# Rows of the first 128 tokens in four runs, and later places for some of the choosing

## The edit

The 256 rows of the first half are gathered and worked on in four runs where there were two: dots of picks 0 to 79 (heads 0 to 4), additions of picks 0 to 39, dots of picks 80 to 127, additions of picks 40 to 127. The second half keeps its two runs. `ROWS` lists the order, `AT` a row's place in it. Gelu and weights are done once for each run of dots. For part 2, `rank_keys` stays at dot 8, `rank_pairs` moves from dot 20 to addition 4, and `name_rows` from dot 32 to addition 11; its scratch space moves as well. Parts 3, 4 and 5 are chosen at additions 50, 72 and 94 (before: 8, 34, 60), part 6 at dot 40 of the second half (before: addition 86 of the first).

```diff
@@ -254,9 +254,12 @@
 
 
 PARTS = ((0, 0, 2), (0, 2, 5), (0, 5, 8), (1, 0, 2), (1, 2, 4), (1, 4, 6), (1, 6, 8))
-FIRST_OF = {256 * c + 16 * h0: part for part, (c, h0, h1) in enumerate(PARTS)}
-SOFT_AT = {24: 3, 49: 4, 74: 5, 99: 6}
-CHOSEN_AT = {8: 3, 34: 4, 60: 5, 86: 6}
+SPANS = ((0, 0, 0, 80), (0, 1, 0, 40), (0, 0, 80, 128), (0, 1, 40, 128), (1, 0, 0, 128), (1, 1, 0, 128))
+ROWS = [(c, up, k) for c, up, k0, k1 in SPANS for k in range(k0, k1)]
+AT = {row: n for n, row in enumerate(ROWS)}
+FIRST_OF = {AT[c, 0, 16 * h0]: part for part, (c, h0, h1) in enumerate(PARTS)}
+SOFT_AT = {(0, 14): 2, (0, 69): 3, (0, 89): 4, (0, 114): 5}
+CHOSEN_AT = {(0, 1, 50): 3, (0, 1, 72): 4, (0, 1, 94): 5, (1, 0, 40): 6}
 BY_PE = range(4, PICKS, 5)
 EACH = len(BY_PE)
 
@@ -264,8 +267,8 @@
 def _released():
 
     out, dve, pe = [], 0, 0
-    for n in range(4 * PICKS):
-        if n // PICKS % 2 and n % PICKS in BY_PE:
+    for c, up, k in ROWS:
+        if up and k in BY_PE:
             pe += 1
             out.append(("used_p", pe))
         else:
@@ -275,6 +278,7 @@
 
 
 RELEASED = _released()
+WEIGHED = {(0, 0): 1, (0, 40): 2, (1, 0): 3}
 SLOT = [n % 2 if n < FIRST else (n - FIRST + 2) % SLOTS for n in range(4 * PICKS)]
 USES = [SLOT[:n + 1].count(SLOT[n]) for n in range(4 * PICKS)]
 BEFORE_IT = [max((m for m in range(n) if SLOT[m] == SLOT[n]), default=None) for n in range(4 * PICKS)]
@@ -508,6 +512,11 @@
         def modcol(v, n=DC, j=0):
 
             return mod[:, v * DC + j:v * DC + j + n]
+
+        def released(c, up, k):
+
+            name, count = RELEASED[AT[c, up, k]]
+            return S[name], count
 
         def wait_freed(engine, group):
 
@@ -1183,7 +1192,7 @@
                 if c:
                     pe.wait_ge(S["xout"], 4)
                 for i, k in enumerate(BY_PE):
-                    n = (2 * c + 1) * PICKS + k
+                    n = AT[c, 1, k]
                     pe.wait_ge(S["diag"], c * EACH + i + 1)
                     pe.wait_ge(S[f"gat{SLOT[n]}"], 16 * USES[n])
                     for b in range(4):
@@ -1623,19 +1632,25 @@
                 g = gsm_t[:, 128 * c + 16 * h0:128 * c + 16 * h1]
                 A(g, g, ACT.Exp).then_inc(S["gg"], 1)
 
-            for part in range(3):
+            for part in range(2):
                 soften(part)
-            for c in range(2):
-                act.wait_ge(S["used"], c * (2 * PICKS - EACH) + PICKS)
-                A(dots_t[:, c * P:(c + 1) * P], dots_t[:, c * P:(c + 1) * P], ACT.Gelu).then_inc(S["gel"], 1)
-                act.wait_ge(S["wgt"], c + 1)
-                for i, k in enumerate(BY_PE):
-                    if c == 0 and k in SOFT_AT:
-                        soften(SOFT_AT[k])
-                    if c * EACH + i >= 2:
-                        act.wait_ge(S["used_p"], c * EACH + i - 1)
-                    A(mix[:, i % 2, 0:P], ident, ACT.Identity,
-                      scale=dots_t[:, c * PICKS + k:c * PICKS + k + 1]).then_inc(S["diag"], 1)
+            for c, up, k0, k1 in SPANS:
+                if not up:
+                    if c == 1:
+                        soften(6)
+                    act.wait_ge(*released(c, 0, k1 - 1))
+                    A(dots_t[:, c * P + k0:c * P + k1], dots_t[:, c * P + k0:c * P + k1], ACT.Gelu).then_inc(S["gel"], 1)
+                    continue
+                act.wait_ge(S["wgt"], WEIGHED[c, k0])
+                for k in BY_PE:
+                    if k0 <= k < k1:
+                        i = c * EACH + BY_PE.index(k)
+                        if (c, k) in SOFT_AT:
+                            soften(SOFT_AT[c, k])
+                        if i >= 2:
+                            act.wait_ge(S["used_p"], i - 1)
+                        A(mix[:, i % EACH % 2, 0:P], ident, ACT.Identity,
+                          scale=dots_t[:, c * PICKS + k:c * PICKS + k + 1]).then_inc(S["diag"], 1)
 
 
         @block.gpsimd
@@ -1722,7 +1737,7 @@
                 load_a(q)
 
             for n in range(4 * PICKS):
-                c, up, k = n // (2 * PICKS), n // PICKS % 2, n % PICKS
+                c, up, k = ROWS[n]
                 slot, table, pick = SLOT[n], a["up"] if up else a["down"], c * PICKS + k
                 if n in FIRST_OF:
                     pool.wait_ge(S["eix"], 1 + FIRST_OF[n])
@@ -2510,7 +2525,8 @@
                 sh = [P, n, 16, 16]
                 tf = top_f[:, us, :].rearrange("p (u h) k -> p u h k", h=2)
                 at = 2048 * c + 256 * h0
-                hot = flat(acts[:, 16:32, :])[:, at:at + 256 * n].rearrange("p (u k a) -> p u k a", u=n, k=16)
+                room = flat(a_acc[:, 0:2, :])[:, 768:] if part == 2 else flat(acts[:, 16:32, :])[:, at:]
+                hot = room[:, 0:256 * n].rearrange("p (u k a) -> p u k a", u=n, k=16)
                 for x, (op, arg) in enumerate(((ALU.logical_shift_right, 4), (ALU.bitwise_and, 15))):
                     whole, part_f, out = dec[x][:, vs, :], dec[2 + x][:, vs, :], dec[4 + x][:, vs, :]
                     link(TS(whole.bitcast(I32), pick[:, vs, :].bitcast(I32), arg, None, op))
@@ -2534,7 +2550,7 @@
 
             def dot(c, k):
 
-                n, at = 2 * c * PICKS + k, c * PICKS + k
+                n, at = AT[c, 0, k], c * PICKS + k
                 dve.wait_ge(S[f"gat{SLOT[n]}"], 16 * USES[n])
                 V.tensor_tensor_reduce(gslot[SLOT[n]], gslot[SLOT[n]], hf[c], 1.0, 0.0, ALU.mult, ALU.add,
                                        dots_t[:, at:at + 1]).then_inc(S["used"], 1)
@@ -2575,44 +2591,52 @@
                             link.wait()
                             ins.then_inc(S["xout"], 1)
 
-            for c in range(2):
-                for k in range(6 if c == 0 else 0, PICKS):
-                    if c == 1 and k == 16:
+            def weigh(c, k0, k1):
+
+                cc = slice(c * P + k0, c * P + k1)
+                dve.wait_ge(S["gel"], WEIGHED[c, 40 if (c, k0) == (0, 80) else 0])
+                TT(dots_t[:, cc], dots_t[:, cc], gsm_t[:, cc], ALU.mult).then_inc(S["wgt"], 1)
+                dve.wait_ge(S["wgt"], WEIGHED[c, 40 if (c, k0) == (0, 80) else 0])
+
+            def add_row(c, k):
+
+                n, at = AT[c, 1, k], c * PICKS + k
+                slot, weight = gslot[SLOT[n]], dots_t[:, at:at + 1]
+                dve.wait_ge(S[f"gat{SLOT[n]}"], 16 * USES[n])
+                if k == 0:
+                    TS(p_acc[c], slot, weight, None, ALU.mult).then_inc(S["used"], 1)
+                else:
+                    dve.wait_ge(S["used"], RELEASED[n][1] - 1)
+                    STT(p_acc[c], slot, weight, p_acc[c], ALU.mult, ALU.add).then_inc(S["used"], 1)
+
+            for c, up, k0, k1 in SPANS:
+                for k in range(6 if (c, up, k0) == (0, 0, 0) else k0, k1):
+                    if (c, up, k) == (1, 0, 16):
                         finish(0)
-                    if c == 0 and k == 8:
+                    if (c, up, k) == (0, 0, 8):
                         rank_keys(2)
-                    if c == 0 and k == 20:
+                    if (c, up, k) == (0, 1, 4):
                         rank_pairs(2)
-                    if c == 0 and k == 32:
+                    if (c, up, k) == (0, 1, 11):
                         name_rows(2)
-                    if c == 0 and k == 44:
-                        for part in range(3):
+                    if (c, up, k) in CHOSEN_AT:
+                        choose(CHOSEN_AT[c, up, k])
+                    if (c, up, k) == (0, 0, 60):
+                        for part in range(2):
                             normalise(part)
-                    dot(c, k)
-                if c:
-                    for part in range(3, 7):
+                    if not up:
+                        dot(c, k)
+                    elif k not in BY_PE:
+                        add_row(c, k)
+                if not up:
+                    for part in {(0, 80): (2,), (1, 0): (3, 4, 5, 6)}.get((c, k0), ()):
                         normalise(part)
-                cc = slice(c * P, c * P + P)
-                dve.wait_ge(S["gel"], 1 + c)
-                TT(dots_t[:, cc], dots_t[:, cc], gsm_t[:, cc], ALU.mult).then_inc(S["wgt"], 1)
-                dve.wait_ge(S["wgt"], 1 + c)
-                for k in range(PICKS):
-                    n, at = (2 * c + 1) * PICKS + k, c * PICKS + k
-                    if c == 0 and k in CHOSEN_AT:
-                        choose(CHOSEN_AT[k])
-                    if k in BY_PE:
-                        continue
-                    slot, weight = gslot[SLOT[n]], dots_t[:, at:at + 1]
-                    dve.wait_ge(S[f"gat{SLOT[n]}"], 16 * USES[n])
-                    if k == 0:
-                        TS(p_acc[c], slot, weight, None, ALU.mult).then_inc(S["used"], 1)
-                    else:
-                        dve.wait_ge(S["used"], RELEASED[n][1] - 1)
-                        STT(p_acc[c], slot, weight, p_acc[c], ALU.mult, ALU.add).then_inc(S["used"], 1)
```

(10 more changed lines are left out.)

## The program it belongs to

```python
v1, i1 = lax.top_k(s[:, :, 0], PEER_TOPK)
v2, i2 = lax.top_k(s[:, :, 1], PEER_TOPK)
cand = (v1[..., :, None] + v2[..., None, :]).reshape(T, PEER_HEADS, PEER_TOPK * PEER_TOPK)
cidx = (i1[..., :, None] * PEER_KEYS + i2[..., None, :]).reshape(T, PEER_HEADS, PEER_TOPK * PEER_TOPK)
vals, pick = lax.top_k(cand, PEER_TOPK)
eidx = jnp.take_along_axis(cidx, pick, axis=-1)
g = jax.nn.softmax(vals, axis=-1)
...
def chunk(args):                      # 128 tokens at a time
    x_c, e_c, g_c = args
    act = jax.nn.gelu(jnp.einsum('td,thkd->thk', x_c, down[e_c]), approximate=False) * g_c
    return jnp.einsum('thk,thkd->td', act, up[e_c])
```

## The kernel as it stood

| what | value |
|---|---|
| median of 3 runs | 3499.49 us (3492.52, 3499.49, 3504.14) |
| span of the profiled execution, first to last instruction | 3494.1 us |
| VectorE busy | 2875.2 us (82%) |
| TensorE busy | 2382.4 us (68%) |
| GpSimd busy | 1259.2 us (36%) |
| DMA moved | 1069.00 MB, mean 306 GB/s |

### Profiler output for the unedited kernel

How to read it: one execution, slowest core, us unless ns; L and a number is a source line. 1 busy time by engine, 2 the same in 40 slices (tenths; PEclk the granted TensorE clock), 3 DMA queues, 4 the chain that set the end, 5 groups by cost and what they waited for, 6 DMA issues and landing times.

```text
span 3494.1 us, 38094 instructions
## 1 busy us (share of the span) xinstructions
PE 2382.4 (68%) x14750; PEld 2035.6 (58%) x14750; DVE 2875.2 (82%) x3467; ACT 1009.5 (29%) x1529; POOL 1259.2 (36%) x975
## 2 busy tenths in 40 slices
PE   8869999989899999999989899300044430003444
PEld 7859999988788888888989779200011110001111
DVE  7698867867886886887777857899999999998777
ACT  1404433434644544453565545100000000000000
POOL 6351101101110110110000000468866788887663
PEclk7779999989999999999999999655567665556777
DMA  9517968868796996896454245899999999999998
GB/s 362 211 25 284 343 241 297 328 242 286 263 324 242 325 326 240 316 324 210 157 170 133 83 159 188 326 383 427 427 427 427 407 427 425 427 427 427 427 427 346
DMA packets 223692, 1069.00 MB, mean 306 GB/s; under 512 B 24344, under 2 KB 30488, under 8 KB 157592
## 3 DMA queue, kind: packets, MB, share of 16 engines
q0 software_dynamic: 119808, 704.70, 50.6%
q1 hardware_dynamic: 103704, 361.87, 29.0%
HBM read 1062.80 MB, written 3.67 MB: 305 GB/s over the span
## 4 chain that ended last, share of the span: by engine, by line
PE 52%; DVE 18%; POOL 15%; DMA 9%; issue 4%; ACT 2%; DVEq 0%; SPq 0%; ACTq 0%
PE ps L593 52%; POOL wide L1734 6%; DMA wide<-in_up,idx_t 5%; DVE acts L2611 5%; POOL wide_b L1734 4%; POOL raws L1734 3%; DMA wide_b<-in_up,idx_t 2%; DVE wide L2539 1%; POOL a_acc L1734 1%; DMA a_raws<-in_ada 1%; DVE a_raws L2468 1%; DVE a_acc L1774 1%; DMA raws<-in_up,idx_t 1%; DVE a_raws L2465 1%; ACT acts L1274 1%
## 5 line engine op out<-in xcount | busy, mean ns | idle before, releaser
L593 PE MATMUL ps<-opa_both,w_hi 128*128 128x256 f32 (+1 forms) x5024 | 1153.8, 318 | 44.1 <-DVE opa_both L1833 23.9
L1750 DVE TENSOR_TENSOR raws_r<-raws,w_hi 128x1024 fp32r<-128x1024 f32 x607 | 729.2, 1224 | 286.0 <-ACT w_hi L1213 281.8
L593 PEld LDWEIGHTS ps<-opa_both,w_hi 128*128 128x128 f32 x5024 | 832.4, 194 | 107.2 <-issue 41.3
L593 PE MATMUL ps<-opa_both,raws_r 128*128 128x256 f32 x3152 | 883.4, 284 | 0.0
L1213 ACT ACTIVATE w_hi<-raws 128x1024 fp32r<-128x1024 f32 x607 | 637.8, 1057 | 710.8 <-PE ps L593 440.8
L593 PEld LDWEIGHTS ps<-opa_both,raws_r 128*128 128x128 f32 x3152 | 609.5, 193 | 7.4
L1649 POOL DMA_DIRECT2D a_raws<-in_ada x320 | 169.2, 529 | 1183.3 <-DVE a_acc L1774 925.8
L593 PE MATMUL ps<-opb_both,w_hi 128*128 128x512 f32 (+1 forms) x1952 | 578.3, 361 | 4.8 <-DVE opb_both L2434 4.8
L593 PE MATMUL ps<-opb_both,raws_r 128*128 128x256 f32 x1616 | 442.3, 282 | 0.0
L1774 DVE SCALAR_TENSOR_TENSOR a_acc<-a_raws,csil,a_acc 128x1024 f32<-128x1024 f32 x317 | 400.9, 1297 | 15.1 <-DMA a_raws<-in_ada 15.0
L593 PEld LDWEIGHTS ps<-opb_both,w_hi 128*128 128x128 f32 x1952 | 343.4, 190 | 57.2 <-DVE opb_both L2434 5.7
(11 more groups left out here) (438 smaller groups left out, 3411.1 us busy)
## 6 DMA issues: line engine op xcount, KB each, us to landing
raws<-in_w SPq DMA_DIRECT2D x607, 512.0 KB, 4.6
a_raws<-in_ada POOLq DMA_DIRECT2D x320, 512.0 KB, 5.8
a_raws<-in_ada SPq DMA_DIRECT2D x28, 512.0 KB, 8.5
raws<-in_ada SPq DMA_DIRECT2D x24, 512.0 KB, 9.5
acts<-in_ada SPq DMA_DIRECT2D x12, 512.0 KB, 7.8
x_res<-in_xT SPq DMA_DIRECT2D x1, 2048.0 KB, 12.6
out<-x_res SPq DMA_DIRECT2D x2, 1024.0 KB, 24.2
wide<-in_up,idx_t POOLq DMA_INDIRECT x109, 25.9
```

What stands on the lines that cost most here:

```text
L593: return nc.tensor.matmul(out, lhs, rhs, start=start, stop=stop)
L1750: TT(w_lo[p % RAW].rearrange("p b n -> p (b n)"), raw[p % RAW], w_hi[p % HI][:, :, :].rearrange("p b n -> p (b n)").bitcast(F32), ALU.subt ...
```

## Measured

Change in run time: -0.26%.

Over 19 runs of each, the median fell from 3499.02 us to 3488.09 us. The ratio is 0.9974 with a 95% interval of 0.9967 to 0.9981, so 6.6 to 11.5 us of 3499 us; the point estimate is 9.1 us and the medians differ by 10.9 us.

What follows compares the result with a forecast made beforehand. The prediction took the row gathers, at 427 GB/s, to bound the stage, not an engine. Three dry spells would go, 4.3 + 4.6 + 3.6 = 12.4 us, so 3499.5 - 12.4 = 3487 us, range 3479 to 3498.

Steps and rivals of the forecast that it cites:

- The main cause: Gather stage, 2345 to 3475 us: transfers at 427 GB/s bound it; three dry spells go, 12.4 us in all.
- the 4.3 + 4.6 us: Dry spells after the ranking of pairs (4.3 us) and after the naming (4.6 us), both forecast to go.
- the 14 buffers cover 34 us of lag: Row buffers of the gathers: fourteen cover 34 us of VectorE's lag; only after that do transfers run dry.
- the last spell of 3.6 us: Dry spell after the last of four choices in the additions, 3.6 us, forecast to go.
- a lag near 30 us after the naming: Ranking of pairs and naming, moved into the first 40 additions: lag peaks near 30 us there, by its count.
- about 27 us after the choice of part 6: Choice of part 6, in the second half's dots: lag reaches about 27 us, by its count.
- The choice of part 6 among the dots of the second half: Second half's dots: lag about 27 us at this choice, within the 34 us the buffers cover.
- the rival that the prediction named: VectorE still late everywhere, spells only move, second-half choice adds about 7 us: 3506 us; chance of slower 0.08.
- The extra hand-overs to ScalarE: Added hand-overs from the change: under 1 us each, and covered.

## Afterwards

### Why the prediction was right, and where steps of it missed

The prediction was 3487 us, 12.4 us less; measured were 3488.09 us and, by the ratio, 9.1 us less (6.6 to 11.5).

**The main cause, as predicted.** The stage is bound by the gathers at 427 GB/s, and in the spells that the change moves, time is lost where GpSimd waits for VectorE to free one of the 14 row buffers. The ranking of pairs and the naming of heads 5 to 7 stood right behind the ranking of keys, before VectorE had won anything back. GpSimd in the kernel before, at the ranking of pairs and then at the naming (start, duration, what it issues, its idle time before and what ended it):

```profile
2275.86 0.94 POOL L1734 DMA_INDIRECT wide_b<-in_down,idx_t  x1 [0.30 <-issue]
2284.52 2.75 POOL L1734 DMA_INDIRECT a_acc<-in_down,idx_t  x1 [7.73 <-DVE a_raws L2539]
...
2309.70 1.02 POOL L1734 DMA_INDIRECT wide_b<-in_down,idx_t  x1 [0.31 <-issue]
2318.25 2.75 POOL L1734 DMA_INDIRECT wide_b<-in_down,idx_t  x1 [7.53 <-DVE a_raws L2539]
```

Both times it waits over 7 us, until VectorE's next dot (L2539). The stretch from 2275 to 2450 us, which holds both, moved 406 GB/s before and 427 GB/s after: 8.6 us, close to the 4.3 + 4.6 us that the prediction counted there. With these two pieces alone put back to their early dots, the ratio to the kernel before was 1.0003 and the gather stage (from the first gather after the eight early ones to the end) took 1282.6 us, as before the change, against 1274.4 us with it.

**The step that missed: that the 14 buffers cover 34 us of lag, so that the third choice costs nothing and the last spell of 3.6 us goes.** The transfers still ran dry there, for 3.2 us. VectorE's choices ended at 2657.35, 2717.61 and 2777.88 us, 60.3 us apart, while the transfers need 22 x 2.456 = 54.0 us for 22 rows; so the lag grows from choice to choice. How far VectorE is behind can be read from TensorE, which here waits for each of its rows (every fifth) and begins it as it lands. When the second choice ended, VectorE took the row of addition 72, and TensorE had begun that of addition 79 at 2716.70 us: VectorE was 7 rows and 0.9 us behind, some 18 us, and no spell followed (427 GB/s from 2717 to 2760 us). When the third ended, VectorE took the row of addition 95 just as TensorE began that of addition 104:

```profile
2777.88 2.34 DVE L2610 SCALAR_TENSOR_TENSOR acts<-wide,a_raws,acts 128x2048 f32<-128x2048 f32 x1
2777.93 6.52 PE L602 MATMUL ps<-raws,mix 128*128 128x512 f32 x8 [6.43 <-DMA raws<-in_up,idx_t]
```

That is 9 rows, 22 us, and the spell followed. So the prediction was right that this lag stays under 14 x 2.46 = 34 us, but the buffers cover only something between 18 and 22 us, as a buffer does not fill the moment the choice ends. GpSimd in the kernel after, at the third choice:

```profile
2767.78 0.93 POOL L1749 DMA_INDIRECT wide<-in_up,idx_t  x1 [0.30 <-issue]
2769.02 0.94 POOL L1749 DMA_INDIRECT wide<-in_up,idx_t  x1 [0.30 <-issue]
2780.49 0.93 POOL L1749 DMA_INDIRECT wide<-in_up,idx_t  x1 [10.54 <-DVE acts L2610]
2783.30 2.99 POOL L1749 DMA_INDIRECT wide<-in_up,idx_t  x1 [1.88 <-DVE acts L2610]
```

One whole addition (2.3 us) comes first, then the issue (0.9 us, the next one 3.0 us), then the landing. The row issued at 2780.49 us, that of addition 109, has landed when TensorE begins it:

```profile
2791.14 6.74 PE L602 MATMUL ps<-wide,mix 128*128 128x512 f32 x8 [6.69 <-DMA wide<-in_up,idx_t]
```

This is 13.3 us after the end of the choice. An estimate from these rows is a cover of 34.4 - 13.3 = 21 us. With the choices 34 rows apart instead of 22, where the rows take 83.5 us and VectorE 16.2 + 27.2 x 2.456 = 83.0 us, nothing adds up, and the stretch over all three choices moved 427 GB/s throughout.

**Its counts of lag were too high as well, and there the two errors cancelled.** It counted a lag near 30 us after the naming and about 27 us after the choice of part 6, starting from a full 34 us at the first spell. With a cover of 21 us both places would have run dry, and neither did. VectorE left the naming for addition 11 at 2444.94 us, and TensorE began the row of addition 19 as it landed, at 2449.18 us: the lag was 8 x 2.456 - 4.2 = 15.4 us. Just before the choice of part 6 VectorE waited for its rows, so its lag after it is at most the 16.2 us of the choice. That these two places stay clean was forecast rightly, but with margins that were not the real ones.

**The choice of part 6 among the dots of the second half** was called safe, and it was: no spell follows it. But it was not needed either. With part 6 chosen back in the first half, all four choices 26 additions apart from addition 42 on, the ratio was 0.9972 (0.9957 to 0.9987) and the stage 1272.8 us.

**The four runs**, which the prediction took for the way in which the two pieces get their rows, are not needed. In the old two runs, with the two pieces at dots 38 and 62 and the choices 34 additions later, the ratio was 0.9973 (0.9959 to 0.9988) and the stage 1275.2 us. Both moves are needed there: the two pieces alone gave 1280.0 us (early loss down from 8.6 to 2.5 us, late loss up from 4.3 to 8.1 us), the choices alone 1282.5 us. So the rival that the prediction named, that dry spells only move, is in good part what happens in two runs when the later choices stay close behind.

**The extra hand-overs to ScalarE** cost nothing that shows: up to 2900 us VectorE waited for ScalarE's Gelu once, for 0.3 us.

What stays open: the stage times are of one execution each, and spells and stage agree only to about 2 us (with part 6 chosen back in the first half, the late loss is 1.1 us more than after the change and the stage 1.6 us shorter). Differences of 1 to 2 us between the change, that arrangement, the one with the choices 34 rows apart and the one in two runs are not settled.

### What to carry to other kernels

Where a stage is bound by transfers, side work on the consuming engine is free as long as the lag it leaves fits into the buffers; so put each piece where enough has been won back since the last one, and count the cover as the buffers less the time from the end of the side work to the first new landing. Follow the saved time to the next place where the same engine falls behind: a spell that is removed early can come back later, unless that work moves too. Before building a new order of the work, try the same placement in the old order.

### What the runs showed of the hardware

The pace of GpSimd's indirect issues follows what VectorE does. In the kernel after, an issue takes 0.93 us beside the small instructions of a choice, 1.91 us beside dots and 2.15 us beside additions; with the gap of 0.30 us that is one issue per 2.21 us or per 2.45 us, just the pace of the dots and of the additions. So during additions GpSimd issues no faster than the transfers run (2.46 us per row), buffers freed by TensorE's rows wait, and they are issued in a rush of one per 1.24 us once the next choice begins. GpSimd in the kernel after, across the start of the third choice:

```profile
2757.90 2.16 POOL L1749 DMA_INDIRECT wide_b<-in_up,idx_t  x1 [0.30 <-issue]
2760.36 2.15 POOL L1749 DMA_INDIRECT a_acc<-in_up,idx_t  x1 [0.30 <-issue]
2762.81 0.93 POOL L1749 DMA_INDIRECT wide_b<-in_up,idx_t  x1 [0.30 <-issue]
2764.05 0.94 POOL L1749 DMA_INDIRECT raws<-in_up,idx_t  x1 [0.30 <-issue]
```

Among the dots of the kernel after:

```profile
2300.55 1.91 POOL L1749 DMA_INDIRECT wide<-in_down,idx_t  x1 [0.30 <-issue]
2302.76 1.91 POOL L1749 DMA_INDIRECT wide_b<-in_down,idx_t  x1 [0.30 <-issue]
```

The Trainium skill, on the page "SBUF — State Buffer", section "Who interferes with whom", says that a VectorE instruction with two SBUF inputs contends with a GpSimd instruction that reads SBUF. The trace agrees: dots and additions both read two such inputs, the issue reads its indices there, and it took 1.91 and 2.15 us for 0.93 us. The issues that overlap dots or additions above end 0.7 to 0.9 us after VectorE begins its next instruction (at 2301.57, 2303.78, 2759.35 and 2761.61 us); beside two instructions of the naming with two inputs, 0.96 us each, an issue took only 1.01 us (at 2438.97 us).

The gathers held 427 GB/s from HBM for over a millisecond, with one core in use. The Trainium skill's page "DMA: Bandwidth & Descriptors", section "Where 436 GB/s comes from", puts about 358 GB/s, half of what two cores share, as the HBM limit of a core and 435 GB/s as the ceiling of the SBUF side; the measurement is above the first and just under the second, and it decides here.
